# A two-layer decoder step: key and query turns moved behind the transposes in the first attention, sample keys moved into the second, and its dummy products taken out

## The diff under test

Three things change. In the first attention a job stands behind the transposes of its step on TensorE and, in ScalarE's order, ahead of the exponentials; one job goes in each of the steps 1 to 9 (before: steps 2 to 9, two of them in step 6), and VectorE's `spread`, which job 0 waits for, moves from the end of step 1 to step 0. In the second attention the 64 dummy products go. In the DSA front the sample keys' sum, rotation, turn and copy and the five stores of keys and values leave the block; a class `LateKeys` does them within the attention: GpSimd's part ahead of its tiles 4 to 6, the turn and the copy in step 6, the stores ahead of the loads of the cached rows. Two of the four prompt value evacuations of the front go from ScalarE to VectorE.

```diff
-    AT = {2: (0,), 3: (1,), 4: (2,), 5: (3,), 6: (4, 5), 7: (6,), 8: (7,), 9: (8,)}
...
+class LateKeys:
+    def __init__(self, e, z, z_low, kt):
...
+    def rotate(self, pool, part):
...
+        if part == 0:
+            pool.tensor_tensor(rows, rows, self.z_low[:, :], ALU.add).then_inc(self.added.sem, 1)
+            self.chain = Chain(pool, self.rotated)
+        if part == 1:
+            self.added.wait(pool, 1)
+            rope_products(self.chain, pool, *rope_args)
+        if part == 2:
+            rope_sums(self.chain, pool, *rope_args)
+    def turn(self, pe, bank):
+        self.rotated.wait(pe, 4)
+        for c in range(2):
+            m = pe.transpose(bank[:, c * TS:(c + 1) * TS], self.z[0:TS, NT - 1, 1024 + c * P:1024 + (c + 1) * P], self.e.ident[0:TS, 0:TS])
+        m.then_inc(self.turned.sem, 1)
+    def copy(self, act, bank):
+        self.turned.wait(act, 1)
+        act.activation(self.kt[:, :, TP:T], bank[:, 0:2 * TS].rearrange("p (c b) -> p c b", b=TS), ACT.Copy).then_inc(self.copied.sem, 1)
+    def store(self, sp):
+        e, z = self.e, self.z
+        kv = e.dsa_kv_p[0, 0].rearrange("(t p) c k d -> p t (c k d)", p=P)
+        for t in range(4):
+            sp.dma_start(kv[:, t, :], z[:, t, 1024:1536]).then_inc(e.stored, 16)
+        self.rotated.wait(sp, 4)
+        sp.dma_start(e.dsa_kv_s[0].rearrange("b s c k d -> (b s) (c k d)"), z[0:TS, 4, 1024:1536]).then_inc(e.stored, 16)
+        e.stores += 5
...
 # attention, GpSimd
             for m in range(M):
+                if late is not None and 4 <= m < 7:
+                    late.rotate(pool, m - 4)
...
 # attention, TensorE
-            if opening is None:
-                warm_up(e, pe, o_ps[0][:, 0:P], 64)
-            else:
+            if opening is not None:
                 opening.first_turns(pe)
...
                     scores(n + 2)
-                if opening is not None and n in opening.AT:
-                    opening.job(pe, opening.AT[n][0])
+                if late is not None and n == 6:
+                    late.turn(pe, o_ps[1])
                 if n >= 1:
                     for m in tiles_of(n - 1):
                         turn(m)
+                if opening is not None and 1 <= n <= opening.JOBS:
+                    opening.job(pe, n - 1)
...
-                if opening is not None and n in opening.AT:
-                    for k in opening.AT[n][1:]:
-                        opening.job(pe, k)
...
 # attention, ScalarE
                 if j == 1:
                     copy(s)
+                if opening is not None and 1 <= n <= opening.JOBS:
+                    opening.job_copy(act, n - 1)
                 if n + 2 < N:
                     for m in tiles_of(n + 2):
                         exp(m)
-                if opening is not None and n in opening.AT:
-                    for k in opening.AT[n]:
-                        opening.job_copy(act, k)
+                if late is not None and n == 6:
+                    late.copy(act, o_ps[1])
...
 # attention, VectorE
+                if n == 0 and opening is not None:
+                    opening.spread(dve)
...
-                if n == 1 and opening is not None:
-                    opening.spread(dve)
...
 # dsa_front: SyncE, GpSimd, TensorE, ScalarE, VectorE
-            k_rot.wait(sp, 8)
-            k_rot_dve.wait(sp, 4)
-            z_act.wait(sp, evacuated(NT - 1, 3) + 4)
-            kv = e.dsa_kv_p[0, 0].rearrange("(t p) c k d -> p t (c k d)", p=P)
-            for t in range(4):
-                sp.dma_start(kv[:, t, :], z[:, t, 1024:1536]).then_inc(e.stored, 16)
-            sp.dma_start(e.dsa_kv_s[0].rearrange("b s c k d -> (b s) (c k d)"), z[0:TS, 4, 1024:1536]).then_inc(e.stored, 16)
...
-            low(3)
-            low_added.wait(pool, 4)
-            rope_sample(chain, pool, 1024, KV, p_cos, p_sin)
...
-            k_rot.wait(pe, 8)
-            for c in range(2):
-                m = pe.transpose(pair_ps[:, 1, c * TS:(c + 1) * TS], z[0:TS, NT - 1, 1024 + c * P:1024 + (c + 1) * P], e.ident[0:TS, 0:TS])
-            m.then_inc(k_turned.sem, 1)
...
-            for t in (2, 0, 1, 3):
-                evacuate_values(t)
+            for t in (2, 0):
+                act.activation(z[:, t, 1280:1536], banks[t][:, 256:512], ACT.Copy, scale=e.rs_col[:, t:t + 1])
             k_turned.wait(act, 1)
             act.activation(kt[:, 0, 0:TP], x0[:, :], ACT.Copy)
-            k_turned.wait(act, 3)
-            act.activation(kt[:, :, TP:T], pair_ps[:, 1, 0:2 * TS].rearrange("p (c b) -> p c b", b=TS), ACT.Copy)
...
+            for t in (1, 3):
+                dve.tensor_scalar(z[:, t, 1280:1536], banks[t][:, 256:512], e.rs_col[:, t:t + 1], None, ALU.mult)
             k_turned.wait(dve, 2)
             dve.tensor_copy(kt[:, 1, 0:TP], pair_ps[:, 0, :])
```

More of the change, by code:

```diff
@@ L1172, in copy_job @@
     return copy(dst[:, TP:T], sample_ps[:, 0:TS], scale)
+class LateKeys:
+    def __init__(self, e, z, z_low, kt):
+        self.e, self.z, self.z_low, self.kt = e, z, z_low, kt
+        self.added, self.rotated, self.turned, self.copied = e.sig(
+            "df_low_added", "df_k_rotated", "df_k_turned", "df_turn_read_act")
+        self.chain = None
+    def rotate(self, pool, part):
+        e = self.e
+        rows = low_row_of(self.z, 1024)
+        rope_args = (self.z[0:TS, 4:5, 1024:1024 + KV * HD], KV, e.cos[0:TS, 4:5, :], e.sin[0:TS, 4:5, :],
+                     e.rms[:, 0:KV * 16], e.rs[:, 0:KV * 16])
+        if part == 0:
[22 more added lines that the diff above has]
+        e.stores += 5
 class Branch:
@@ L1179, in __init__, with attention @@
         self.kt, self.v_of, self.bias, self.gate = kt, v_of, bias, gate
-def attention(e, name, qt, branches, compressed, ot, prefetch, aside=None, prepare=None, opening=None):
+def attention(e, name, qt, branches, compressed, ot, prefetch, aside=None, prepare=None, opening=None, late=None):
     nc = e.nc
@@ L1368, in _ @@
                             compressed_values(s - 1)
+                        if late is not None and s == 2:
+                            late.copied.wait(pe, 1)
                         values(s - 1, 0)
@@ L2344, in low_row_of, with dsa_front @@
     return z[0:TS, NT - 1, col:col + 512]
-def dsa_front(e, z, qt, kt, bias, s_s, spare):
+def dsa_front(e, z, z_low, qt, kt, bias, s_s, spare):
     nc = e.nc
@@ L2375, in sb @@
             return ctx.enter_context(nc.sbuf_tensor(f"dsa_{n}", shape, dt))
-        z_low = sb("z_low", [TS, 512])
         qi_t, ki_t, wi = spare[:, 0:4, :], sb("ki_t", [P, 1, T]), sb("wi", [P, NT, N_IDX])
@@ L2422, in _ @@
             sp.dma_start(e.dsa_idx_s[0].rearrange("b s d -> (b s) d"), z[0:TS, 4, 2048:2112]).then_inc(e.stored, 16)
-            k_rot.wait(sp, 8)
-            k_rot_dve.wait(sp, 4)
-            z_act.wait(sp, evacuated(NT - 1, 3) + 4)
-            kv = e.dsa_kv_p[0, 0].rearrange("(t p) c k d -> p t (c k d)", p=P)
-            for t in range(4):
-                sp.dma_start(kv[:, t, :], z[:, t, 1024:1536]).then_inc(e.stored, 16)
-            sp.dma_start(e.dsa_kv_s[0].rearrange("b s c k d -> (b s) (c k d)"), z[0:TS, 4, 1024:1536]).then_inc(e.stored, 16)
-            e.stores += 7
+            e.stores += 2
         @block.gpsimd
@@ L2729, in evacuate_keys @@
                 act.activation(z[:, t, 1024:1280], banks[t][:, 0:256], ACT.Copy, scale=e.rs_col[:, t:t + 1]).then_inc(z_act.sem, 1)
-            def evacuate_values(t):
-                act.activation(z[:, t, 1280:1536], banks[t][:, 256:512], ACT.Copy, scale=e.rs_col[:, t:t + 1]).then_inc(z_act.sem, 1)
             def copy(job, dst, src, scale):
@@ L2913, in _ @@
             rope_prompt(Chain(dve, k_rot_dve), dve, 1152, 2, t_cos, t_sin)
+            for t in (1, 3):
+                dve.tensor_scalar(z[:, t, 1280:1536], banks[t][:, 256:512], e.rs_col[:, t:t + 1], None, ALU.mult)
             k_turned.wait(dve, 2)
             dve.tensor_copy(kt[:, 1, 0:TP], pair_ps[:, 0, :])
-    pads.base += 2
-    packed.base += 1
+    for s, n in ((pads, 2), (packed, 1), (low_added, 3), (k_rot, 4), (k_turned, 2), (x_act, jobs_of(True, Q1_SAMPLE))):
+        s.base += n
     e.h_n += 1
@@ L2941, in dsa @@
         s_s, top_s = sb("is_s", [TS, 257], ctx=front), sb("is_top", [TS, 8], ctx=front)
-        dsa_front(e, z, qt, kt, bias, s_s, ot)
+        z_low = sb("z_low", [TS, 512], ctx=front)
+        dsa_front(e, z, z_low, qt, kt, bias, s_s, ot)
         chosen, = e.sig("sample_chosen")
@@ L2963, in dsa, with prefetch @@
         v_at = lambda kc, kv: z[:, kc, 1280 + kv * HD:1280 + (kv + 1) * HD]
[L2964 to L2967, removed]
+        late = LateKeys(e, z, z_low, kt)
+        def prefetch(sp):
+            late.store(sp)
+            sample_loads(e, sp, rows, lambda i, page: e.cache_dsa_kv[0, ds(page, 1)].rearrange("o p c k d -> (o p) (c k d)"),
+                         landed, 0, 16, e.table)
+        attention(e, "dsa_att", qt, [Branch(kt, v_at, bias)], None, ot, prefetch, choose_sample,
```

(1 more changed line is left out.)

## What the kernel has to compute

```python
for layer in range(2):
    xp = xp + 0.5 * swiglu(rmsnorm(xp, norm_g[layer, 0]), w_ffn_in[layer, 0], w_ffn_out[layer, 0])   # and xs
    hp, hs = rmsnorm(xp, norm_g[layer, 1]), rmsnorm(xs, norm_g[layer, 1])
    if layer == 0:
        yp, c_p, s_p, w_p = nsa_prompt(hp, ...); ys, c_s, s_s, w_s = nsa_sample(hs, ...)
    else:
        yp, kv_p, ki_p = dsa_prompt(hp, ...); ys, kv_s, ki_s = dsa_sample(hs, ...)
    xp, xs = xp + yp, xs + ys
    xp = xp + 0.5 * swiglu(rmsnorm(xp, norm_g[layer, 2]), w_ffn_in[layer, 1], w_ffn_out[layer, 1])   # and xs

def dsa_project(h, w_in, pos):                      # q, kv, indexer q, indexer k, indexer weights
    z = h @ w_in
    q = rope(z[..., :1024], pos)
    kv = stack([rope(k, pos), v])                   # an output, and what the attention reads
    ...
def dsa_attend(...):                                # masked by the topk of the indexer's score
    s = einsum('btkgd,btmkd->btkgm', q, k) * HEAD_DIM ** -0.5
    p = masked_softmax(s, valid)
    return einsum('btkgm,btmkd->btkgd', p, v)
```

## Where the time went without the edit

| | |
|---|---|
| median of 3 runs | 2280.9 us (2277.08 to 2282.07) |
| the profiled execution | 2275.85 us |
| its span | 2274.0 us |
| granted TensorE clock, mean | 0.994 |
| PE busy | 2212.0 us (97%) |
| PE weight load busy | 2019.8 us (89%) |
| DVE busy | 1056.2 us (46%) |
| ACT busy | 766.9 us (34%) |
| POOL busy | 326.6 us (14%) |
| mean DMA rate | 89 GB/s |

### One profiled run, no edit

The page is one execution under the profiler, slowest core; times in us unless marked ns, Lnnn a source line. Parts: engine busy times, 40 slices in busy tenths (PEclk is TensorE's granted clock), DMA queues, the critical chain, the costliest instruction groups (busy, mean ns, idle before and its releaser), DMA issues. The chain is left out here.

```text
span 2274.0 us, 42713 instructions
## 1 busy us (share of the span) xinstructions
PE 2212.0 (97%) x17156; PEld 2019.8 (89%) x17156; DVE 1056.2 (46%) x1793; ACT 766.9 (34%) x1252; POOL 326.6 (14%) x411
## 2 busy tenths in 40 slices
PE   8999999999799999999999999999998999999999
PEld 8999999778455799999999999999666599999998
DVE  5433443444577454424444433444375844433442
ACT  4221222344565332212223222222254633222222
POOL 0000003102355120000020000003174420000002
PEclk9999999999999999999999999999999999999999
DMA  4332332434240223323332332332213023332332
GB/s 132 92 105 81 92 94 82 123 112 126 110 121 1 75 87 89 101 85 92 98 87 84 92 99 87 89 103 72 75 53 117 1 75 93 92 102 75 91 101 76
DMA packets 328217, 202.57 MB, mean 89 GB/s; under 512 B 11666, under 2 KB 308042, under 8 KB 328058
## 3 DMA queue, kind: packets, MB, share of 16 engines
q1 hardware_dynamic: 328122, 201.29, 29.9%
HBM read 194.74 MB, written 10.70 MB: 90 GB/s over the span
## 5 line engine op out<-in xcount | busy, mean ns | idle before, releaser
L161 DVE TENSOR_TENSOR w_lo<-w_stage,w_hi 128x1024 fp32r<-128x1024 f32 (+1 forms) x268 | 358.5, 1338 | 811.5 <-ACT w_hi L154 811.3
L154 ACT ACTIVATE w_hi<-w_stage 128x1024 fp32r<-128x1024 f32 (+1 forms) x278 | 314.1, 1130 | 724.8 <-PE y_ps L168 338.1
L166 PE MATMUL gate_ps<-h_hi,w_hi 128*128 128x260 f32 x1408 | 399.6, 284 | 8.0 <-DVE h_lo L190 4.4
L167 PE MATMUL gate_ps<-h_lo,w_hi 128*128 128x260 f32 x1408 | 398.7, 283 | 0.0
L166 PE MATMUL up_ps<-h_hi,w_hi 128*128 128x260 f32 x1408 | 398.1, 283 | 0.0
L166 PE MATMUL y_ps<-a_hi,w_hi 128*128 128x260 f32 x1408 | 398.0, 283 | 0.0
L167 PE MATMUL up_ps<-h_lo,w_hi 128*128 128x260 f32 x1408 | 397.9, 283 | 0.0
L168 PE MATMUL gate_ps<-h_hi,w_lo 128*128 128x260 f32 x1408 | 397.6, 282 | 0.0
L167 PE MATMUL y_ps<-a_lo,w_hi 128*128 128x260 f32 x1408 | 397.5, 282 | 0.0
L168 PE MATMUL y_ps<-a_hi,w_lo 128*128 128x260 f32 x1408 | 397.5, 282 | 0.0
L168 PE MATMUL up_ps<-h_hi,w_lo 128*128 128x260 f32 x1408 | 396.9, 282 | 0.0
(11 more groups left out here) (464 smaller groups left out, 3058.0 us busy)
## 6 DMA issues: line engine op xcount, KB each, us to landing
w_stage<-w_ffn_in SPq DMA_DIRECT2D x176, 512.0 KB, 3.7
w_stage<-w_ffn_out SPq DMA_DIRECT2D x64, 704.0 KB, 4.5
w_stage<-w_nsa_in SPq DMA_DIRECT2D x20, 512.0 KB, 3.6
w_stage<-w_dsa_in SPq DMA_DIRECT2D x16, 512.0 KB, 3.6
nsa_cmp_pages<-cache_nsa_cmp SPq DMA_DIRECT2D x16, 256.0 KB, 3.4
w_stage<-w_nsa_out SPq DMA_DIRECT2D x8, 512.0 KB, 3.7
w_stage<-w_dsa_out SPq DMA_DIRECT2D x8, 512.0 KB, 3.9
nsa_win_s<-state_nsa_win SPq DMA_DIRECT2D x1, 4080.0 KB
```

The costliest lines, as they stand in the source:

```text
L154: act.activation(e.w_hi[slot][:, 0:cols], e.w_stage[slot][:, 0:cols], ACT.Copy).then_inc(e.hi_done, 1)
L161: dve.tensor_tensor(e.w_lo[slot][:, 0:cols], e.w_stage[slot][:, 0:cols], e.w_hi[slot][:, 0:cols].bitcast(F32), ALU.subtract).then_inc(e.lo ...
L166: pe.matmul(out, w_hi, x_hi, start=first, stop=False)
L167: pe.matmul(out, w_hi, x_lo, start=False, stop=False)
```

## On the chip

The kernel now needs 1.1% less time.

| | before | after |
|---|---|---|
| median | 2280.61 us (2277.08 to 2282.07, 4 runs) | 2254.64 us (2251.31 to 2258.2, 4 runs) |
| ratio | | 0.989, 95% interval 0.9875 to 0.9905 |
| the profiled execution, its span | 2275.85, 2274.0 us | 2258.2, 2256.1 us |
| granted TensorE clock, mean | 0.994 | 0.994 |

The change made the kernel 26.0 us faster by the medians (25.1 us by the ratio, 22 to 28.5 us by its interval), where 18.5 us were forecast. The median lies 7.4 us under the 2262 us of the forecast and 0.4 us under its range's lower end of 2255 us; the ratio, put on the 2280.9 us that the forecast started from, gives 2255.8 us. So the time lies at the lower edge of the range.

The account below looks back on a forecast made before the run. The prediction took TensorE in the first attention's opening to be held by the jobs' single bank; 11.5 us there plus 7 us in the second attention, 18.5 us, gave 2262.4 us, 8 in 10 within 2255 to 2271 us.

Parts of the forecast that it names:

- 18.5 us were forecast: Whole kernel: the sum of 11.5 us from the first attention and 7 us from the second, ending at 2262.4 us.
- That the single bank of the jobs holds TensorE, and not TensorE's own work: First attention's opening: a job ahead of the transposes waits for ScalarE's copy of the job before, 3.00 us idle.
- 11.5 us were forecast: First attention, scores of step 4 to values of step 10: 11.5 us off, some spread delay and stalls kept.
- 14.7 us of stalls and half-clock work: First attention, scores of step 4 to values of step 10: the part of 43.66 us that is stalls and half-clock work.
- VectorE's spread, moved to step 0, would delay the maxima: First attention: the spread, whose wait is 2.21 us, only moves earlier and will delay maxima instead.
- the second attention's 21.90 us, taken as the floor: Second attention: the same steps without jobs take 21.90 us, against 43.66 us in the first.
- The second attention, 7 us forecast: Front and second attention: 6.5 us of dummies and about 3 us of front, less what is given back, leave 7 us.
- the front's end: Front's end, with the sample keys' chain and five stores behind 2.52 us of idle TensorE: about 3 us earlier.
- first scores at the lower clock: Second attention's start: without dummies the first scores run at 1.2 GHz for some microseconds, about 2 us lost.
- the late sample keys: Second attention: GpSimd's late rotation delays its scaling by about 0.5 us.
- The strongest way to the other side: Second attention's opening stays at 1.2 GHz for 28 us and more, new stalls open, near 2288 us; slower 0.03.
- That the gain reaches the end: After both attentions: TensorE stays busy, so the sum, 18.5 us, should reach the end.

## Looking back

### Why the prediction was right in its direction and short in its size

The main cause of the measured 26.0 us, about two thirds of it, is that a closed loop of orders in the first attention's opening was opened. The nine jobs there (turns of query and key columns on TensorE) share one bank that ScalarE has to copy out. Before the change, job, transposes, VectorE's copy and maxima, exponentials, ScalarE's copy of the bank and the next job formed a chain. One turn of it in the trace of the kernel before (all engines):

```profile
609.85 0.66 PE L1097 MATMUL nsa_att_o_ps<-const,nsa_z 128*128 128x128 f32 x4 [1.00 <-ACT nsa_kt L1142]
610.34 1.04 PE L1307 MATMUL nsa_att_t_ps<-const,nsa_att_p 128*128 128x128 f32 x8
610.98 1.29 DVE L1458 COPY nsa_att_pt<-nsa_att_t_ps 128x512 f32<-128x512 f32 x2 [2.39 <-PE nsa_att_t_ps L1307]
...
612.18 0.68 DVE L1440 CUSTOM_DVE_ANT_0 nsa_att_p<-nsa_att_s_ps,nsa_att_diagonal 128x512 f32<-128x512 f32 x1
...
612.91 0.72 ACT L1389 ACTIVATE nsa_att_p<-nsa_att_p,nsa_att_neg_max 128x512 f32<-128x512 f32 x1 [3.11 <-DVE nsa_att_neg_max L1440]
...
614.33 0.57 ACT L1142 ACTIVATE nsa_kt<-nsa_att_o_ps 128x512 f32<-128x512 f32 x1
614.96 0.66 PE L1097 MATMUL nsa_att_o_ps<-const,nsa_z 128*128 128x128 f32 x4 [3.00 <-ACT nsa_kt L1142]
```

From job to job that is 5.11 us; after the change the nine jobs follow each other every 3.0 us on average (592.35 to 616.46 us), and TensorE waits nowhere between them. With the first attention's part of the change alone the kernel took 2261.55 us against 2276.8 us, and the stretch from the scores of steps 2 and 3 to the second compressed product fell from 46.20 to 29.31 us: 13.8 us of waits are gone and about 2.9 us of half-clock work. The other third comes from the second attention: 6.5 us of dummy products and 3.5 us at the front's end, less 3.1 us that are given back.

- That the single bank of the jobs holds TensorE, and not TensorE's own work: right. The forecast named both the job's place ahead of the transposes and the copy's place behind the exponentials. The runs give their weights: with only the job put back ahead of the transposes the stretch was 0.65 us longer, with only the copy put back behind the exponentials 5.55 us, with both put back 15.6 us. Each move opens the loop for the most part; the costs don't add, since they are two links of the same loop.
- The size of this term is the step that failed. 11.5 us were forecast and 16.9 us were measured. The forecast had worked out 14.7 us of stalls and half-clock work from the same steps without jobs in the second attention, and then taken off some 3 us because VectorE's spread, moved to step 0, would delay the maxima and other stalls would stay. Neither came: after the change TensorE's list of waits in the stretch from step 4 on is empty, and with the first attention's part alone TensorE took 5.11 us from the first scores to the first transposes behind the scores of steps 2 and 3, the same 5.11 us as before. So the spread, which had cost a wait of 2.21 us, now costs TensorE nothing. The 14.7 us were short too, as 17.4 us went from the stretch that they stand for (43.66 to 26.22 us). The first of the nine jobs now lies ahead of step 4. Each of the others takes 0.53 us of TensorE's time behind the transposes (from the start of a job at 597.56 us to that of the next scores at 598.09 us), not 0.66 us. And the second attention's 21.90 us, taken as the floor, held a wait of 0.31 us on GpSimd.
- That the earlier spread or the one job in each step might make the gain: with both of these kept and the two orders put back, the kernel took 2273.01 us against 2279.38 us (ratio 0.9977); with the second attention's part alone, timed beside it, 2274.58 us (0.9976). By themselves they give nothing that the times can show, and 1.26 us of the stretch. What the two orders would give without them was not run.
- The second attention, 7 us forecast: 6.95 us by the two traces, 5.5 us (2.5 to 8.2) with that part alone. The terms: the front's end 3.5 us (3 forecast), the dummy products 6.5 us (6.5 forecast), first scores at the lower clock 0.9 us given back (2 forecast), the late sample keys 2.2 us given back (0.5 forecast). That the sum came out so near is partly luck: the last two are mis-sized against each other. What the lower clock takes back also changes with the execution: over the five traces without dummy products it was nothing once, 0.9 us three times and 2.1 us once. The price of the late keys stood again in the trace of that part alone, with waits of 1.29 and 0.93 us. GpSimd's addition for them (1.26 us) and the first products of their rotation (0.8 us) stand ahead of its scaling and made TensorE's wait on that 1.28 us, where it was 0.31 us. Their copy stands behind exponentials on ScalarE and so came over 4 us after its turn (1744.64 against 1740.38 us), and TensorE waited 0.92 us for it: the same order that the change took out of the first attention. A copy ahead of the exponentials was not run here. Which of the moves out of the front shortened its end was not separated either.
- The strongest way to the other side, that without dummy products the clock stays at 1.2 GHz through the opening of the second attention, did not come: the first scores ran at a mean granted clock of 0.68, and in the next stretch, from the turn of step 1 on, it was 1.00. In none of the five traces without dummy products did the lower clock outlast the first scores, which took 6.2 us at most.
- That the gain reaches the end: right; from the values of step 10 of the second attention to the end of the span it took 502.9 us before and 503.3 us after.

What stays open: the changed stretches give 23.8 us and the medians 26.0 us. The ratio's interval (22 to 28.5 us) holds both, so nothing more is claimed.

### What to carry to other kernels

Where a job is interleaved with a pipeline through one shared bank, follow the loop from one job to the next through every engine's program order: what counts is the instruction that the releasing copy stands behind, and a copy belongs ahead of work that needs later results (here it was worth 5.5 us by itself and 15.6 us together with the job's place). A stretch of the same pipeline without the jobs, from the same trace, gives the floor; take off from it only stalls that a row shows. Where moves are two links of one loop, measure each alone and both together, since one of them alone can hide what the other is worth.

### What the runs showed of the hardware that was not expected

What the 64 dummy products cost differs by almost a factor of two from one execution to the next. The windows rows of exactly the dummy products, first in the kernel before (2.52 us of idle TensorE ahead), then with the first attention's part alone (the same gap):

```profile
1737.12:1743.60 6.48, 6.48 (x64) 6.41 (x64) 0.00 (x0) 1.24 (x1) 0.00 (x0) 0.54 0.53 161
```

```profile
1723.83:1729.00 5.17, 5.17 (x64) 5.07 (x65) 0.00 (x0) 1.25 (x1) 0.00 (x0) 0.69 0.39 117
```

With the whole change and the dummies put back, so that TensorE is idle for 1.03 us only, they took 3.66 us at a granted clock of 1.00. A product took 101 ns in the first case (6.48 / 64) and 57 ns in the last. The Trainium skill (TensorE: Matmul & The Clock Gate, "Wait — 56ns, not 53.3ns?") gives 106.7 and 55.6 ns from start to start for 128 columns at the two levels. The last case agrees within 3%; the first, at a mean of 0.54, is a mixture of mostly slow and some fast products and lies just under the page's slow figure.

Whether the clock has fallen behind a given gap is not the same from one execution to the next either. The scores at the start of the second attention, without dummies and with the same 1.03 us of idle TensorE ahead in all five traces, took 4.97 us at 0.67 to 0.71 in three of them. In the kernel with the jobs ahead of the transposes and in the one with both orders put back, which have the same program there, the rows are

```profile
1716.82:1720.89 4.07, 3.42 (x24) 1.78 (x24) 3.07 (x17) 4.02 (x12) 0.77 (x3) 1.00 0.68 258
```

```profile
1734.42:1740.61 6.19, 6.17 (x24) 3.23 (x24) 3.50 (x17) 4.69 (x14) 1.62 (x4) 0.51 0.45 169
```

So the gap alone does not tell what the dummies cost or save. In code that no kernel here changes, 551 to 554 us from the start, the granted clock was 1.00 in the profile of before and 0.54 in that of after. The Trainium skill (same page, "What's actually happening") says that the number of slow products differs between runs of the same kernel with the phase of the clock's control at the start; these traces agree that it differs, and that the phase is the reason no run here shows. The consequence for reading: a difference of 1 to 3 us between two traces can lie in untouched code, so it is taken stretch by stretch.
